# A two-block transformer layer on one core: front over halves of memory, tail by token halves, rotated queries waiting for their own tile

## The diff under test

Front: the memory's first two tiles and the later half of each of the first four weight panels are loaded ahead of the rest; the keys are opened over feature tiles 4 to 7 for all four panels and closed over tiles 0 to 3, in four banks instead of two. The gains arrive in two transfers, and two products of zeros are left of four. The memory's squared sum is multiplied after the first two panels are closed, as before. Rotated queries: each rotation waits for the copy of its own tile. Tail: the last pair's first token half is completed ahead of the last two products; sums, scale and scaling are done by token halves, and a tile is stored once its second half is scaled. The diff, cut to its core:

```diff
-        LAST_HALVES = [(KD - 2, slice(0, HT)), (KD - 1, slice(HT, T)), (KD - 2, slice(HT, T)), (KD - 1, slice(0, HT))]
+        LAST_HALVES = [(KD - 2, 0), (KD - 1, 0), (KD - 1, 1), (KD - 2, 1)]
...
-            def memory_keys(g):
-
-                o = dense_bank()
-                for n in range(2):
-                    w = [weight() for _ in range(KD)]
-                    for i, c in enumerate(MEM_ORDER):
-                        if g == 0 and n == 0:
+            def memory_keys(late, panels):
+
+                for q in panels:
+                    g, n = divmod(q, 2)
+                    pe.wait_ge((panel_in if late else later_half_in)[q].sem, 16)
+                    for i, c in enumerate(MEM_ORDER[4 * late:4 * late + 4]):
+                        if q == 0:
                             next_h()
-                        last = mm(o[:, n * M:(n + 1) * M], w[c], memg[:, c, :], start=i == 0, stop=i == KD - 1)
-                        if g == 1 and n == 1 and i < KD - 1:
+                        last = mm(bank[g + 2 * n][:, 0:M], ring[:, q, c, :], memg[:, c, :],
+                                  start=late == 0 and i == 0, stop=late == 1 and i == 3)
+                        if q == 3 and c != MEM_ORDER[-1]:
                             h_used.inc(last)
-                end_group(last)
+                    if late and n == 1:
+                        state["block"] += 2 * KD
+                        end_group(last)
 
             pe.wait_ge(zeros_ready.sem, 1)
-            for _ in range(4):
+            for _ in range(2):
                 mm(bank[7][:, :], sq[:, 3, 0:P], sq[:, 3, :], start=True, stop=True)
-            memory_keys(0)
+            memory_keys(0, range(4))
+            memory_keys(1, range(2))
             pe.wait_ge(ones_in.sem, 16)
             state["total"] += 1
             pe.wait_ge(total_ready.sem, state["total"])
             single("a", con("ones"), mem_squares[:, MEM_ORDER[0], :], M)
-            memory_keys(1)
+            memory_keys(1, range(2, 4))
...
             fill(work, 22)
-            pe.wait_ge(dense_act.sem, reads("act", start["front"] + 7))
             for i in range(4):
+                pe.wait_ge(dense_act.sem, reads("act", start["front"] + 4 + i))
                 single("v", con("rot2"), q2[:, i, :])
                 fill(work)
...
                 if final:
                     part_done.inc(sixth())
+                    seventh(closes=False)
+                    part_done.inc(fourth(closes=True))
+                    fifth()
                 else:
                     fourth()
...
                 last = product(p3, summed(3), lambda k: prod[:, HF + k, HT:T], closes=True)
...
-            o = take_bank("a")
             pe.wait_ge(total_ready.sem, state["total"] + 1)
-            mm(o[:, :], con("ones"), slot(0), start=True, stop=False)
-            for n, (i, part) in enumerate(LAST_HALVES):
-                pe.wait_ge(square_ready.sem, 6 * KD + KD - 2 + n + 1)
-                last = mm(o[:, part], con("ones"), slot(i)[:, part], start=False, stop=n == 3)
-            a_done.inc(last)
+            for late in range(2):
+                o, part = take_bank("a"), tok(late, HT)
+                mm(o[:, part], con("ones"), slot(0)[:, part], start=True, stop=False)
+                for n, (i, half_) in enumerate(LAST_HALVES):
+                    if half_ == late:
+                        pe.wait_ge(square_ready.sem, 6 * KD + KD - 2 + n + 1)
+                        last = mm(o[:, part], con("ones"), slot(i)[:, part], start=False, stop=n % 2 == 1)
+                a_done.inc(last)
...
-            act.dma_start(cols[:, :], cols_d).then_inc(cols_in.sem, 16)
+            act.dma_start(cols[:, 0:16], cols_d[:, 0:16]).then_inc(cols_first_in.sem, 16)
+            act.dma_start(cols[:, 16:NCOLS], cols_d[:, 16:NCOLS]).then_inc(cols_in.sem, 16)
...
+            for late in range(2):
+                part = tok(late, HT)
+                for n, (i, half_) in enumerate(LAST_HALVES):
+                    if half_ == late:
+                        act.wait_ge(x_added.sem, 2 * KD + KD - 2 + n + 1)
+                        do(fn(slot(i)[:, part], x[:, i // 2 + 4 * (i % 2), part], ACT.Square), square_ready)
+                o = a_in()
+                do(fn(slot(0)[:, part], o[:, part], ACT.Ln, bias=col("eps6"), scale=1.0 / D), a_read)
+                do(fn(bank[late][:, part], slot(0)[:, part], ACT.Exp, bias=col("zero"), scale=-0.5),
+                   later_scale_ready if late else rinv_ready)
+                do(fn(slot(0)[:, part], slot(0)[:, part], ACT.Exp, bias=col("zero"), scale=-0.5), scale_ready)
             for i in (1, 3, 5):
                 act.wait_ge(x_final.sem, i + 1)
                 act.dma_start(out_d[:, i, :], h[:, i, :]).then_inc(out_done.sem, 16)
...
+                if j == 3:
+                    dve.wait_ge(p1_copied.sem, n + 1)
+                    tt(tmp[:, 0, 0:HT], p1_sbuf, a[:, HT:T], ADD)
+                    add_half(upper[:, 0:HT], tmp[:, 0, 0:HT], x_added)
+                    dve.wait_ge(part_done.sem, parts_before(SETS + n) + 2)
+                    tt(u2, p1_sbuf, b[:, 0:HT], ADD)
+                    dve.wait_ge(part_done.sem, parts_before(SETS + n) + 3)
+                    tt(uu[:, 1], u2, c[:, HT:T], ADD)
+                    tt(tmp[:, 1, 0:HT], uu[:, 1], c[:, 0:HT], ADD)
+                    add_half(lower[:, 0:HT], tmp[:, 1, 0:HT], x_added)
+                    add_half(lower[:, HT:T], uu[:, 1])
+                    add_half(upper[:, HT:T], u2)
+                    gained(j, 0)
+                    dve.wait_ge(dense_done.sem, g + 1)
+                    add_half(lower[:, HT:T], d[:, HT:T], x_added)
+                    add_half(upper[:, HT:T], d[:, HT:T])
+                    add_half(upper[:, HT:T], d[:, 0:HT], x_added)
+                    gained(j + 4, 0)
+                    gained(j, 1)
+                    gained(j + 4, 1)
...
-            for i in range(KD):
-                if i not in SCALED_BY_POOL:
-                    tt(h[:, i, :], h[:, i, :], bank[0][:, :], MUL, x_final)
+            for late in range(2):
+                part = tok(late, HT)
+                if late:
+                    dve.wait_ge(later_scale_ready.sem, 1)
+                for i in range(KD):
+                    if i not in SCALED_BY_POOL:
+                        tt(h[:, i, part], h[:, i, part], bank[late][:, part], MUL, x_final if late else dve_chain)
...
+            sp.dma_start(mem[:, 4:6], memt[:, 4:6]).then_inc(mem_first_in.sem, 16)
+            first_half(0, 0)
+            sp.dma_start(mem[:, 6:8], memt[:, 6:8]).then_inc(mem_early_in.sem, 16)
+            for q in range(1, RING):
+                first_half(q, 0)
+            sp.dma_start(mem[:, 0:4], memt[:, 0:4]).then_inc(mem_in.sem, 16)
+            for q in range(RING):
+                first_half(q, 1)
```

More of the change, by code:

```diff
@@ L314, in build @@
             "operand_sums_ready", "square_sum_done", "square_sum_read", "qc_ready"))
+        later_scale_ready = signal("later_scale_ready")
         down_used, x_added, p1_copied = signal("down_used"), signal("x_added"), signal("p1_copied")
-        mem_early_in = signal("mem_early_in")
+        mem_early_in, mem_first_in, cols_first_in = signal("mem_early_in"), signal("mem_first_in"), signal("first_cols_in")
+        later_half_in = [signal(f"later_half_of_panel_in{q}") for q in range(RING)]
         gate_summed, gate_th = signal("gate_summed"), signal("gate_th")
@@ L420, in build @@
         assert sorted(source) == [*range(nblocks)]
+        assert all(source[i] == source[i - i % PB] + i % PB and source[i - i % PB] % PB == 0 for i in range(RING * PB))
         panel_parts, panel_count = [], []
@@ L1475, in _ @@
                     p1, p2, p3, p4, p5, p6, p7 = set_begin()
+                    if j == 3:
+                        p4, p5 = p5, p4
                 w = [weight() for _ in range(4 * nk)]
@@ L1499, in sixth, with fourth, fifth, seventh @@
                     return product(p6, summed(1), lambda k: prod_t[1][:, k], opens=True, closes=True)
-                def fourth():
-                    product(p4, lambda c: w[3 * nk + c], lambda k: prod_t[2][:, k], opens=True)
+                def fourth(closes=False):
+                    return product(p4, lambda c: w[3 * nk + c], lambda k: prod_t[2][:, k], opens=True, closes=closes)
+                def fifth():
+                    product(p5, summed(0), lambda k: prod_t[0][:, k], opens=True)
+                def seventh(closes=True):
+                    return product(p7, summed(2), lambda k: prod[:, k, HT:T], closes=closes)
                 if final:
                     part_done.inc(sixth())
+                    seventh(closes=False)
+                    part_done.inc(fourth(closes=True))
+                    fifth()
                 else:
                     fourth()
-                product(p5, summed(0), lambda k: prod_t[0][:, k], opens=True)
-                if not final:
+                    fifth()
```

(58 more changed lines are left out.)

## The program it belongs to

```python
def memory_cross_attn(q, mem, mem_norm_g, w_mem_kv, xq_g, xk_g):   # first block, 4 heads of 128
    ...
    kv = rms_norm(mem, mem_norm_g) @ w_mem_kv                      # [256, 1024] @ [1024, 1024]
    km, vm = kv[..., :X_WIDTH], kv[..., X_WIDTH:]
    ...
def hybrid_layer(x, mem, cos, sin, ...):                           # second block
    h = rmsnorm(x, norm_mix_g)
    proj = h @ w_in
    q, k, v, qi, ki, wi, glu = jnp.split(proj, cuts, axis=-1)
    q = partial_rope(q.reshape(bsz, seq, A_HEADS, HEAD_DIM), cos, sin)   # 8 heads of 64: 4 tiles
    ...
    x = x + (jax.nn.silu(g) * (hf @ w_up)) @ w_down                # [512, 2816] @ [2816, 1024]
    return x
def second_block(x, mem, positions, ..., norm_final_g):
    ...
    return rmsnorm(x, norm_final_g)
```

## The kernel as it stood

| what | us |
|---|---|
| time, median of 3 (1546.82 to 1547.74) | 1547.44 |
| profiled execution, its own time | 1547.55 |
| profiled execution, span of the trace | 1545.8 |
| TensorE busy (98% of the span) | 1521.3 |
| VectorE busy (70%) | 1074.6 |
| ScalarE busy (27%) | 415.7 |
| GpSimd busy (9%) | 131.6 |

### Its profile

The page is one execution under the profiler, slowest core; times in us unless marked ns, Lnnn a source line. Parts: engine busy times, 40 slices in busy tenths (PEclk is TensorE's granted clock), DMA queues, the critical chain, the costliest instruction groups (busy, mean ns, idle before and its releaser), DMA issues.

```text
span 1545.8 us, 23866 instructions
## 1 busy us (share of the span) xinstructions
PE 1521.3 (98%) x9310; PEld 1098.0 (71%) x9310; DVE 1074.6 (70%) x2049; ACT 415.7 (27%) x791; POOL 131.6 (9%) x107
## 2 busy tenths in 40 slices
PE   9999999999999999999999999999999999999997
PEld 7885544457777777676545674587858888888886
DVE  5975857885556546687698993658678887785553
ACT  3345274531111113101465664103010000000001
POOL 0020020032002100000197000000000000000000
PEclk9999999999999999999999999999999999999999
DMA  7122111121111112322122221220222222223321
GB/s 281 68 81 82 55 51 54 49 67 57 43 57 57 57 47 98 123 96 82 61 76 82 68 83 66 85 82 28 74 80 91 84 82 82 85 97 92 91 86 69
DMA packets 48720, 121.62 MB, mean 79 GB/s; under 512 B 5408, under 2 KB 19488, under 8 KB 48352
## 3 DMA queue, kind: packets, MB, share of 16 engines
q1 hardware_dynamic: 47088, 115.89, 22.3%
q10 hardware_dynamic: 1296, 2.89, 0.5%
q0 software_dynamic: 224, 1.31, 0.2%
HBM read 117.98 MB, written 2.10 MB: 78 GB/s over the span
## 4 chain that ended last, share of the span: by engine, by line
PE 84%; DVE 13%; ACT 1%; issue 1%; DMA 0%; DVEq 0%; SPq 0%; ACTq 0%
PE bank L650 16%; PE bank L796 6%; PE opair L1455 4%; PE vpair L1455 4%; PE bank L1455 3%; PE apair L1455 3%; PE vpair L680 3%; PE opair L680 3%; PE opair L1484 2%; PE vpair L1484 2%; DVE arena L2076 2%; DVE arena L2085 2%; PE vpair L730 2%; PE apair L680 2%; DVE arena L2834 2%; PE apair L1484 2%
## 5 line engine op out<-in xcount | busy, mean ns | idle before, releaser
L650 PE MATMUL bank<-h,ring 128*128 128x512 f32 x560 | 254.1, 596 | 0.8 <-ACTq L1618 0.8
L650 PEld LDWEIGHTS bank<-h,ring 128*128 128x128 f32 x560 | 102.8, 190 | 115.7 <-issue 111.4
L2076 DVE TENSOR_TENSOR arena<-ring 128x512 f32<-128x512 f32 (+2 forms) x148 | 91.1, 615 | 73.3 <-DMA ring<-weights 48.1
L650 PE MATMUL bank<-arena,ring 128*128 128x512 f32 (+1 forms) x320 | 119.3, 515 | 2.0 <-ACT arena L1622 1.9
L2085 DVE SCALAR_TENSOR_TENSOR arena<-arena,cols 128x512 f32<-128x512 f32 (+1 forms) x129 | 94.9, 735 | 4.6
L650 PEld LDWEIGHTS bank<-arena,ring 128*128 128x128 f32 x320 | 57.9, 190 | 47.0 <-issue 40.3
L3117 POOL TENSOR_TENSOR arena<-arena 128x512 f32<-128x512 f32 x47 | 61.6, 1310 | 10.4 <-ACT arena L1930 6.9
L2076 DVE TENSOR_TENSOR arena<-arena 128x256 f32<-128x256 f32 (+1 forms) x114 | 57.6, 505 | 6.0 <-PE bank L1007 2.1
L3122 POOL TENSOR_TENSOR h<-h,sq 128x512 f32<-128x512 f32 x2 | 2.5, 1266 | 695.2 <-ACT sq L2040 695.1
L2020 ACT ACTIVATE arena<-arena 128x512 f32<-128x512 f32 x22 | 13.9, 630 | 127.7 <-DVE arena L2085 127.6
L2076 DVE TENSOR_TENSOR arena<-arena,ring 128x512 f32<-128x512 f32 (+2 forms) x74 | 45.0, 609 | 3.7 <-DVE arena L2076 0.6
(11 more groups left out here) (401 smaller groups left out, 3147.4 us busy)
## 6 DMA issues: line engine op xcount, KB each, us to landing
ring<-weights SPq DMA_DIRECT2D x169, 512.0 KB, 3.7
ring<-weights SPq DMA_DIRECT2D x36, 256.0 KB, 3.0
ring<-weights SPq DMA_DIRECT2D x68, 128.0 KB, 2.4
x<-xt SPq DMA_DIRECT2D x8, 512.0 KB, 8.4
ring<-weights SPq DMA_DIRECT2D x40, 64.0 KB, 2.0
cst<-cst_in ACTq DMA_DIRECT2D x1, 1056.0 KB, 7.6
arena<-memt SPq DMA_DIRECT2D x2, 512.0 KB, 6.3
arena<-mem2t POOLq DMA_DIRECT2D x1, 1024.0 KB, 5.0
```

What stands on the lines that cost most here:

```text
L650: last = mm(o[:, 0:n], weight(), src, start=c == 0, stop=c == len(srcs) - 1)
L2076: do(V.tensor_tensor(out, a, b, op), sig)
```

## Expected

The prediction took TensorE as almost never idle between its first key product and last product, so only start, middle wait and final stores could move: 0.8 + 0.6 - 0.7, about 0.7 us gained, giving 1546.7 us, range 1544.7 to 1548.7.

## Measured

The kernel needs nearly the same time, 0.25% more.

The changed kernel takes 1550.92 us (median of 11, 1550.12 to 1551.79) against 1547.01 us for the kernel before (median of 11, 1546.78 to 1547.74): a ratio of 1.0025, with a 95% interval of 1.0017 to 1.0033. The forecast was 1546.7 us, at most 1548.7.

What follows compares the result with a forecast made beforehand.

Steps and rivals of the forecast that it cites:

- the front's term: Start, up to the key products: first product about 1.4 us earlier, partly taken back by tile waits and clock; 0.8 us gained.
- the 1.4 that the keys were to begin earlier: Start: 256 KB each of memory and weights needed instead of 512 KB, bringing the first product forward about 1.4 us.
- The slow start: Start: two zero products end at about 4.7 us, TensorE idles, and the first key products may run at half speed.
- The forecast's own rival: Whole kernel: half speed loses the front 1 us, middle's wait moves, stores end 1.2 us later; 1549.6 us; slower: chance 0.05.
- The middle's term: Rotated queries: the 0.80 us wait for the fourth query tile goes, part may come back; 0.6 us gained.
- the risk that the wait comes back: Rotated queries: the fourth rotation already waits 0.52 us for VectorE, so part of the 0.80 us may return there.
- The tail's term: Stores at the end: scaling begins earlier, but the first store leaves later, near 1539.0 us; 0.7 us lost.
- The forecast's own steps: Tail: first store near 1539.0 instead of 1537.7 us; fuller queue gives back about 0.4 us; counted as 0.7 lost.

## Review

### Why the prediction was wrong

The kernel before took 1547.0 us and the changed one 1550.9, a ratio of 1.0025 (1.0017 to 1.0033). The forecast was 1546.7 us, slightly faster.

**The main cause: the front ends later although it begins earlier, because the memory's squared sum comes 4.03 us later, and VectorE's chain behind it had room for only some 2.** Two things make the sum late, and mending either alone gave about the same back. One is its place in TensorE's order: the new order opens all four panels of keys before it closes any, and the sum, still multiplied after two closed panels, now stands behind 48 of 64 matmuls instead of 32. The other is a slow start of the keys. The sum ran at 18.73 us instead of 14.70. Behind it stands a chain on VectorE: scale the keys, scale eight memory tiles, add up the squares of x; only then can TensorE form the sum over x on which the first norm and all later work wait. Before, VectorE idled 2.10 us within this chain, which ended at 28.92 us, and TensorE's sum over x started at 29.18: two engines arriving together, which looks like no wait at all. In the changed kernel it started at 31.35, and the second product of the first set behind the norm at 43.65 instead of 41.38 us, 2.27 us late; 2.23 us of this still stood at 1530 us. With the sum alone moved one panel later in the kernel before, it came 3.67 us later, the sum over x 1.40 us later, and that kernel took 1548.68 us instead of 1547.34. With the sum moved one panel earlier in the changed kernel, that second product came 1.15 us earlier and the loss against the kernel before fell from 3.91 to 2.30 us.

**The step that failed: the front's term, forecast as 0.8 us gained, was 2.27 us lost.** It had two faults. It let the clock and the wait for the memory's next tiles take 0.6 us of the 1.4 that the keys were to begin earlier. They took 2.33: the keys began 1.75 us earlier, but their last weight load ended at 22.38 us instead of 21.79. And the term was worked out for the key products alone, as if all that follows moved with them; the place of the squared sum, and VectorE's chain behind it, stand in no term. The trace of the kernel before held the warning: VectorE's last addition ended 0.26 us ahead of the product that needed it. No row of idle time of TensorE shows that; it is seen only by following the producers of the next barrier.

**The slow start was named, but too cheaply.** The forecast said that with two zero products instead of four TensorE stands idle before the keys and may run at half speed. It does: the first eight weight loads of the keys take 0.34 us each, where later ones take 0.21, and TensorE's loads had paused for 2.24 us before the first of them and again, for 0.95 us, before the fifth. In the changed kernel with four zero products the loads went from 0.34 to 0.19 us at 5.66 us, after unbroken products since 1.44 us. Its squared sum came 1.09 us earlier than in the changed kernel and its loss fell to 2.09 us. Of the two levels of TensorE's clock, 1.2 and 2.4 GHz, the slow loads fit the lower. The profile's column of the granted clock reads 1.00 in these stretches too, but the trace's first record of the clock, at its full level, lies only at 10.12 us in the changed kernel and at 5.44 us with four zero products; ahead of it the durations tell. The Trainium skill's page "TensorE: Matmul & The Clock Gate" (Part 1: The HAM clock gate) says that the array runs at half rate when it has been idle and at full rate after sustained work; these rows agree, with 0.34 against 0.19 us a load. With both mended, four zero products and the sum one panel earlier, 1.58 us of loss were left, against 1.05 us for the kernel with the old front and the new tail; in the traces the two stand 0.11 us apart at 1528 us. So order and slow start make nearly the whole of the front's loss. In the front itself they don't quite add up: alone they gain 1.15 and 1.09 us at the first set's second product, together 1.59, since VectorE's chain then waits for the second panel's closing products.

**The forecast's own rival came nearest.** It had the front 1 us lost to half speed, the middle's wait only moved and the stores 1.2 us later, 1549.6 us: the right sign for all three. It still lay outside the stated range, and slower by more than 0.2% was given a chance of 0.05. Even the rival priced the front at less than half of what it cost, because it had the slow loads and not the chain behind the sum.

**The middle's term, 0.6 us gained, came to nothing.** TensorE no longer waits 0.80 us for ScalarE's copies, but the third rotation then waits 1.03 us until VectorE has read the first one's bank. VectorE was still in the search for the largest scores until 811.93 us, and the change doesn't touch that. In the kernel with the old front and the new tail, the fourth rotation started at 814.72 us, against 814.71 before. The forecast had seen the risk that the wait comes back, and counted a quarter of it.

**The tail's term, 0.7 us lost, was right in kind and a little small.** By token halves VectorE begins to scale 1.0 us earlier, but it does six first halves before any tile is complete, and tiles are stored whole. The forecast had VectorE begin at 1535.9 us and the first store leave at 1539.0; with the old front and the new tail they came at 1535.91 and 1539.09, where the kernel before has 1536.96 and 1537.68. The DMA engines were then full (371 to 391 GB/s) until shortly before the end; that kernel took 1.05 us more (ratio 1.0008, 0.9999 to 1.0017). The forecast's own steps, a first store 1.3 us later and 0.4 given back, make 0.9 us lost and not 0.7.

**What stays open.** The medians give the front 2.86 us, the traces 2.30: ScalarE's copy in the last pair comes at 1530.27 us in the changed kernel and at 1527.97 with the old front and the new tail. The profiled executions of these two, 2.17 us apart, side with the traces; the rest lies between sessions and executions, as that of the kernel before took 1547.55 us, 0.54 above the median of its eleven. Time less span is 2.1 to 2.2 us in all kernels with the new front and about 1.8 us in those with the old one. What makes it was not tried, but it is no loss of its own: the execution's time less the moment of that copy is 20.52 us in the changed kernel and 20.65 with the old front and the new tail (19.51 in the kernel before), so what stands beside the span is missing inside it. The loads by halves and the four banks were not tried by themselves.

### What to carry to other kernels

When work is brought forward or reordered on the busiest engine, look beyond that engine's own waits: for the next point where all must come together, list what each engine must have done and by how much each was early. A side product that starts another engine's chain, like the sum of a norm, should keep its place in time, even if it interrupts a tidy loop. Splitting a stage into halves helps only if the first complete piece leaves earlier; and a wait that is removed should be followed to the next one on the same buffers.

### What was not expected of the hardware

The 8 KB transfer of the first gains took 4.4 us from issue to landing in the changed kernel, with the memory and the panels moving at the same time. The 256 KB of the memory's first tiles, issued at the same time by SyncE, landed before it, after 4.2 us, and ScalarE's squares of them began only behind the gains, at 5.19 us. The Trainium skill's page "DMA: Bandwidth & Descriptors" (Anatomy of one DMA) puts the fixed cost of a transfer at about 2.0 us, fitted on another path of issue; here it was more than twice that for almost no data.

The moment at which TensorE reached its full rate is not the same from trace to trace. With the same four zero products from 1.44 us on, the first record of the full clock lies at 5.23 us with the old front and the new tail, and at 7.12 us in the kernel before, which begins with the same products; in the other kernels with four of them it lies at 5.44, 5.63 and 7.58 us. The weight loads change with it: in the kernel before one still takes 0.34 us at 6.72 us, and from 7.64 us they take 0.21 or less. There is one trace of each kernel, so whether the kernel or the execution decides is not shown.
